# Weighted sums of gathered rows: four tokens at a time in the four 32-column groups, and a lead of four steps

## The diff under test

On an even V step TensorE's program now does nothing. On the odd step after it, it waits for the four slots of both steps and issues the matmuls of four tokens, one in each of the four 32-column groups, first all for the left half of the row and then all for the right half. `LEAD` goes from 3 to 4, which also makes the two steps of such a four stand side by side in `STEPS`. A slot is given back (`v_used`) by the matmul of the right half, as before.

```diff
-LEAD = 3
+LEAD = 4
...
-                pair = TOKENS[PAIR * j:PAIR * j + PAIR]
-                for i in range(PAIR):
-                    landed(pe, s, i)
+
+                if j % 2 == 0:
+                    return
+                four = TOKENS[PAIR * (j - 1):PAIR * (j + 1)]
+                rows = [(s - 1, i) for i in range(PAIR)] + [(s, i) for i in range(PAIR)]
+                for at, i in rows:
+                    landed(pe, at, i)
                 for c in range(2):
-                    for i, (g, t) in enumerate(pair):
+                    for (at, i), (g, t) in zip(rows, four):
                         mm = pe.matmul(acc[g * QUAD:(g + 1) * QUAD, c], spread[:, g, t * QUAD:(t + 1) * QUAD],
-                                       ring[:, slot_of(s, i), 512 * c:512 * (c + 1)],
+                                       ring[:, slot_of(at, i), 512 * c:512 * (c + 1)],
                                        start=t == 0, stop=t == QUAD - 1)
                         if c:
                             mm.then_inc(sem["v_used"], 1)
```

## The program it belongs to

```python
def peer_ffn(h, w_q, sub_keys, u_tab, v_tab):
...
    def block(xb):                        # 128 tokens
        q = (xb @ w_q).reshape(TB, PH, 2, PEER_DQ // 2)
        s = jnp.einsum('thpd,hpnd->thpn', q, sub_keys).astype(F32)
...
        idx = i0 * NK + i1
        gate = jax.nn.softmax(top_s, axis=-1)
        a = jax.nn.gelu(jnp.einsum('td,thkd->thk', xb, u_tab[idx]).astype(F32), approximate=False)
        w = (gate * a).astype(xb.dtype)
        return jnp.einsum('thk,thkd->td', w, v_tab[idx])
```

## The kernel as it stood

| | |
|---|---|
| time, median of 3 runs | 3336.85 us (3333.29 to 3339.74) |
| profiled execution, time | 3341.89 us |
| its span | 3340.0 us |
| granted TensorE clock, mean over the span | 0.833 |
| busy: PE, VectorE, GpSimd | 69%, 59%, 59% |
| data moved, mean rate | 1257.73 MB, 377 GB/s |
| gathers (software queue) | 1073.87 MB, 81.6% of 16 DMA engines |

### One profiled run, no edit

The page is one execution under the profiler, slowest core; times in us unless marked ns, Lnnn a source line. Parts: engine busy times, 40 slices in busy tenths (PEclk is TensorE's granted clock), DMA queues, the critical chain, the costliest instruction groups (busy, mean ns, idle before and its releaser), DMA issues. The chain is left out here.

```text
span 3340.0 us, 30691 instructions
## 1 busy us (share of the span) xinstructions
PE 2291.4 (69%) x10632; PEld 1308.9 (39%) x10632; DVE 1974.3 (59%) x4625; ACT 350.8 (11%) x657; POOL 1978.6 (59%) x2053
## 2 busy tenths in 40 slices
PE   6889907886857787997947787998688500770176
PEld 4869905355711475334711375333453100110011
DVE  7668996228694577118695387317830999009800
ACT  2121002001200211111200211111110000000000
POOL 0001565665577655676567665677666577777675
PEclk8988558997989987897979988797799855995599
DMA  9556998999999999999999999999999889999998
GB/s 391 182 199 217 409 409 334 409 409 345 402 409 393 379 409 406 357 409 394 401 390 391 379 408 403 331 409 405 389 405 409 326 347 410 409 409 409 409 409 352
DMA packets 347315, 1257.73 MB, mean 377 GB/s; under 512 B 38288, under 2 KB 40592, under 8 KB 347168
## 3 DMA queue, kind: packets, MB, share of 16 engines
q0 software_dynamic: 294912, 1073.87, 81.6%
q1 hardware_dynamic: 52256, 181.94, 14.3%
HBM read 1253.57 MB, written 2.10 MB: 376 GB/s over the span
## 5 line engine op out<-in xcount | busy, mean ns | idle before, releaser
L1604 POOL DMA_INDIRECT ring<-in_u,idx x1024 | 974.6, 952 | 937.9 <-DVE dots L896 451.1
L896 DVE CUSTOM_DVE_ANT_0 ring<-ring,h_now 128x1024 f32<-128x1024 f32 x976 | 1157.7, 1218 | 314.0 <-DMA ring<-in_u,idx 296.8
L351 PE MATMUL acc<-ring,spread 128*32 128x512 f32 x4096 | 925.2, 607 | 460.1 <-DMA ring<-in_v,idx_by_k 455.8
L1604 POOL DMA_INDIRECT ring<-in_v,idx_by_k x1024 | 1000.2, 977 | 401.2 <-issue 237.8
L351 PEld LDWEIGHTS acc<-ring,spread 128*32 128x32 f32 x4096 | 216.0, 110 | 1067.8 <-issue 1055.3
L445 PE MATMUL bank<-hT,wring 128*128 128x256 f32 x2048 | 462.0, 386 | 0.8 <-ACT tmp L1422 0.8
L445 PEld LDWEIGHTS bank<-hT,wring 128*128 128x128 f32 x2048 | 393.5, 194 | 72.4 <-issue 18.8
L1268 DVE TENSOR_REDUCE f_nm<-bank 128x1 f32<-128x128 f32 (+3 forms) x64 | 31.3, 490 | 290.1 <-PE bank L687 290.1
L896 DVE CUSTOM_DVE_ANT_0 ring<-ring,htok 128x1024 f32<-128x1024 f32 x48 | 57.1, 1224 | 170.9 <-DMA ring<-in_u,idx 170.1
L1422 ACT ACTIVATE tmp<-bank 128x256 f32<-128x256 f32 (+3 forms) x212 | 92.3, 436 | 568.5 <-PE bank L445 456.3
L445 PE MATMUL bank<-tmp,wring 128*128 128x256 f32 x512 | 117.6, 392 | 23.3 <-DVEq L1296 20.1
(11 more groups left out here) (203 smaller groups left out, 2024.8 us busy)
## 6 DMA issues: line engine op xcount, KB each, us to landing
wring<-in_wt SPq DMA_DIRECT2D x260, 512.0 KB, 6.8
ring<-in_mt SPq DMA_DIRECT2D x76, 512.0 KB, 8.0
ring<-in_u,idx POOLq DMA_INDIRECT x1024, 12.1
ring<-in_v,idx_by_k POOLq DMA_INDIRECT x1024, 9.4
xT<-in_xt SPq DMA_DIRECT2D x1, 2048.0 KB, 8.5
out_xt<-xT SPq DMA_DIRECT2D x2, 1024.0 KB, 4.5
htok<-in_crow SPq DMA_DIRECT2D x1, 512.0 KB, 9.5
tmp<-in_masks SPq DMA_DIRECT2D x1, 512.0 KB, 14.9
```

Source lines behind the costliest of these rows:

```text
L351: mm = pe.matmul(acc[g * QUAD:(g + 1) * QUAD, c], spread[:, g, t * QUAD:(t + 1) * QUAD], ring[:, slot_of(s, i), 512 * c:512 * (c + 1)], st ...
L896: dve.tensor_tensor_reduce(u, u, h, 1.0, 0.0, ALU.mult, ALU.add, dots[:, b % 2, k:k + 1]).then_inc(sem["dot_ready"], 1)
L1604: pool.indirect_dma_start(ring[:, slot_of(s, i)], None, table, bass.IndirectOffsetOnAxis(ap=rows, axis=0))\
```

## Timing with the edit

Change in run time: +0.48%.

The changed kernel took 3355.34 us, the median of 5 runs (3348.24 to 3357.59), against 3338.49 us before (5 runs): a ratio of 1.0048, 95% interval 1.0032 to 1.0064: slower by about half a per cent, clear of the noise. The execution that was profiled is the fastest of the five, 3348.24 us with a span of 3346.4 us, so the first trace shows less of the loss than the median; a second one follows among the experiments.

A forecast was written before the change was run, and what follows sets the result against it. The prediction took the DMA engines at 409 GB/s as the bound. Winning back half of TensorE's holes gave 15 to 25 us, the lead's effects cancelled and the end stayed the same: 3320 us, between 3290 and 3348.

The forecast's parts named there:

- Four column groups take the four turns of two: In TensorE's sums: four groups take the same four turns, giving back about 1.9 us per four, some 490 us in all.
- Most of the freed time only waits for rows: In the attention: hardly any of TensorE's 490 us is on the path, since the rate already stands at 409 GB/s.
- Half of TensorE's share of the holes after the turns is won back, 15 to 25 us: After turns from dots to sums: five or six turns, 5 to 10 us each TensorE's, half won back, 15 to 25 us.
- The extra step of lead and the extra step for the first four cancel: At the start of the sums: weights gain one step, 2.56 us, and the first four needs one more, so no net change.
- A hole ended by VectorE's dots stays as it is: Where GpSimd waits for VectorE's dots, 478.6 us: the hole at 1900 us (302 GB/s, 6.5 us) stays.
- The end is the same: At the kernel's end: four turns still come after the last row, so no change.
- The strongest way to the slower side: In the ring: slots held up to one step longer, late TensorE costs 3 to 4 us per turn, about 3355 us.

## Looking back

### Why the prediction was wrong

The forecast was 3320 us, faster. Measured were 3355.34 us, slower by 16.9 us. **The main cause of the loss is that the ring's slots are given back in fours, those of the even step one step late, which leaves fewer gathers issued ahead.** With the lead of four and the sums in pairs, giving the even step's slots back one step late, with nothing else changed, took the kernel from 3341.92 to 3356.01 us, at the same granted clock of 0.83. The second part, nearly as large, is the order: setting the last routing's scores behind 724 instead of 716 tokens of sums, with nothing else changed, took the kernel before from 3338.2 to 3350.2 us, and undoing it in the changed kernel took 3355.3 to 3344.5 us. Against both stands what the lead of four gives, about 8 us.

Point by point:

- *Four column groups take the four turns of two.* Right: 16 instructions in 1.92 us where 8 took 1.91, at the full clock. The busy time of the sums fell by 235 us (925.2 to 689.8), not by the forecast 490: a four took 2.69 us on average, between the 1.92 us at 2.4 GHz and the 3.64 us at 1.2 GHz.
- *Most of the freed time only waits for rows.* Right: TensorE's wait for rows ahead of the sums grew from 455.8 to 663.5 us.
- *Half of TensorE's share of the holes after the turns is won back, 15 to 25 us.* This is the step that failed. One hole shrank (339 to 390 GB/s near 2130 us), but just as much with the lead of four and the sums in pairs (398 GB/s), so the freed TensorE did not do it. GpSimd's waits for TensorE stayed at 142 us for 145. They are not the price of TensorE's work alone; they are the full ring, and they end when slots come back, which happens later in fours. Up to 2650 us the kernel with pairs and the lead of four had gained nearly 10 us in gathers; the one with fours 2.6 us in its fastest execution, and in a second one it was 1.6 us behind.
- *The extra step of lead and the extra step for the first four cancel.* They do not. The lead shifts every engine's order, also the weaving of the last routing, where 8 tokens of 1.28 us came ahead of the scores. And it gives something: the lead alone, shift included, costs 3.7 us, the shift alone 12, so the rest of it is worth about 8 us.
- *A hole ended by VectorE's dots stays as it is.* This was said of the one at 1900 us, and it did stay (302 to 324 GB/s). But the largest wait of that kind, 27.6 us from 2651 us on, stood in the kernel before as the longest of GpSimd's 511 waits for VectorE and was passed over. All gains end in it: it grew to 33.9 us, and to 36.9 us with the lead alone, in which everything won before it vanished.
- *The end is the same.* Off by 1.8 us: the last four tokens ran at 1.2 GHz, 3.64 us for 1.91. TensorE was busy 61 of 100 us in the last sums (3200 to 3300 us) instead of 75, and the granted clock there was 0.66 for 1.00.
- *The strongest way to the slower side: slots held up to one step longer, the ring as if it had five steps, about 3355 us.* That is the time that came, and late slots are its main cause. That the figure fits so well is luck: it knew nothing of the 12 us of the order nor of the 8 us that the lead gives. Nor did it say where late slots hurt in the routings, where GpSimd's issues take 2 to 3 us beside VectorE: near 970 us the rate fell to 290 GB/s, for 411 with pairs and the lead of four. That every turn costs 3 to 4 us more is not shown.

So the parts are 12.0 us for the shift, less 8.3 for the rest of the lead, and 14.1 for the late slots; with all three and the sums still in pairs the kernel took 3356.0 us. The changed kernel took 3355.3, so the matmuls in fours, with their lower clock and once the late slots are paid for, bring nothing that the medians show. The 8.3 is a difference of two runs (3350.2 and 3341.9 us), not a part tried alone. Each term is uncertain by some 3 to 5 us, and what the lower clock costs in the changed kernel by itself stays open. How the 14 us divide between the turns and the routings stays open too, and why the lead of four helps the first turn was not tried.

### What to carry to other kernels

In a kernel bound by transfers, as this one, a buffer is worth more the earlier it is given back. Batching the consumer's work saves time on an engine that has some to spare and pays with the reserve of issued transfers; the median time from issue to landing (11.8 us, then 9.3, then 7.6) shows that reserve, and the slowest issues (2 to 3 us for 0.94) show what it is for. Before a constant that shifts one shared order of steps is changed, compare the engines' programs: count what now stands ahead of each step that the longest wait depends on. And look for the longest single wait first: here what the gathers won ahead of it did not count.

### What was not expected of the hardware

- Matmuls of two column groups ran beside those of two others though the program issued them one pair after the other: 16 instructions in 1.94 us, for 1.92 with the four groups in turn.
- A gather's issue on GpSimd took 1.89 to 3.00 us beside VectorE's 128x2048 products and 0.94 us beside the 128x2048 reduction. Beside dots of 128x1024 it took up to 1.99 us where both operands stand in SBUF, and at most 1.04 us in 792 cases where one stands in PSUM.
- The same 16 instructions took 1.92 us or 3.64 us in neighbouring steps of the same steady stretch, each with the same 1.48 us of waiting before it; the granted clock was 1.00 in the one and 0.50 in the other, and 0.66 on average from 3200 to 3300 us.
